# Fetched value rows for 64 tokens of an expert layer, and two passes for 64 more

**Trace summary.** One profiled execution on the slowest core, in us unless ns is written; L12 is line 12 of the kernel. 1 busy time (PEld: TensorE's weight loads), 2 busy tenths in 40 slices (PEclk: granted clock), 3 DMA queues, 4 the chain that ended last, 5 costly groups with the idle time before them and its releaser, 6 DMA issues.

```text
span 3117.4 us, 50269 instructions
## 1 busy us (share of the span) xinstructions
PE 3017.4 (97%) x19492; PEld 2645.2 (85%) x19492; DVE 1927.3 (62%) x4128; ACT 1086.4 (35%) x1488; POOL 522.1 (17%) x295
## 2 busy tenths in 40 slices
PE   7989899999999999999999979999999999999998
PEld 4965559999999998888888868999999998888886
DVE  3875664788785246656656474588787236566566
ACT  3611113435454332222223264334545332222222
POOL 0000000067771000000000000037774000000000
PEclk8999999999999999999999989999999999999999
DMA  6345533777777746666763304667877666667664
GB/s 234 109 162 201 204 122 115 270 176 199 201 191 207 254 153 220 232 206 219 234 204 125 113 31 134 227 173 183 221 168 233 213 203 204 223 203 233 222 205 135
DMA packets 320847, 589.19 MB, mean 189 GB/s; under 512 B 54608, under 2 KB 218576, under 8 KB 316320
## 3 DMA queue, kind: packets, MB, share of 16 engines
q1 hardware_dynamic: 140960, 428.57, 42.6%
q10 hardware_dynamic: 136704, 134.22, 13.1%
q0 software_dynamic: 43008, 23.94, 4.8%
HBM read 482.97 MB, written 103.68 MB: 188 GB/s over the span
## 4 chain that ended last, share of the span: by engine, by line
PE 90%; DVE 5%; DMA 3%; ACT 1%; issue 1%; SPq 0%; DVEq 0%; ACTq 0%
PE ps L1192 34%; PE ps L590 14%; PE ps L591 14%; PE ps L592 14%; PE ps L1168 3%; DMA ring<-in_ada 2%; DVE arena L1608 2%; PE ps L563 1%; PE ps L651 1%; PE ps L700 1%; PE ps L1141 1%; PE ps L682 1%; PE ps L767 1%; PE ps L617 0%; PE ps L619 0%
## 5 line engine op out<-in xcount | busy, mean ns | idle before, releaser
L1608 DVE TENSOR_TENSOR w_lo<-ring,w_hi 128x1024 fp32r<-128x1024 f32 x576 | 702.5, 1222 | 416.2 <-ACT w_hi L1261 415.6
L590 PE MATMUL ps<-hT_hi,w_hi 128*128 128x384 f32 x2576 | 869.7, 338 | 1.1 <-ACT arena L1537 1.1
L591 PE MATMUL ps<-hT_lo,w_hi 128*128 128x384 f32 x2576 | 860.7, 334 | 0.0
L592 PE MATMUL ps<-hT_hi,w_lo 128*128 128x384 f32 x2384 | 796.9, 334 | 0.0
L1261 ACT ACTIVATE w_hi<-ring 128x1024 fp32r<-128x1024 f32 x378 | 400.1, 1060 | 954.1 <-PE ps L592 782.5
L1192 PE MATMUL ps<-w_hi,ga_hi 128*128 128x512 f32 x1512 | 596.5, 395 | 0.0
L1192 PE MATMUL ps<-w_hi,ga_lo 128*128 128x512 f32 x1512 | 596.5, 395 | 0.0
L1192 PE MATMUL ps<-w_lo,ga_hi 128*128 128x512 f32 x1512 | 596.5, 395 | 0.0
L2413 POOL DMA_INDIRECT g_dram<-arena x256 | 494.9, 1933 | 296.2 <-DVE arena L2245 160.3
L590 PEld LDWEIGHTS ps<-hT_hi,w_hi 128*128 128x128 f32 x2576 | 483.5, 188 | 4.0 <-issue 3.5
L591 PEld LDWEIGHTS ps<-hT_lo,w_hi 128*128 128x128 f32 x2576 | 483.8, 188 | 0.5
(11 more groups left out here) (325 smaller groups left out, 2238.6 us busy)
## 6 DMA issues: line engine op xcount, KB each, us to landing
ring<-in_u SPq DMA_DIRECT2D x256, 512.0 KB
ring<-in_v SPq DMA_DIRECT2D x256, 512.0 KB
ring<-in_ada SPq DMA_DIRECT2D x96, 512.0 KB
act_dram<-arena SPq DMA_DIRECT2D x256, 192.0 KB
arena<-g_dram ACTq DMA_DIRECT2D x32, 1536.0 KB, 10.2
arena<-act_dram ACTq DMA_DIRECT2D x32, 1536.0 KB, 16.7
g_dram<-arena ACTq DMA_DIRECT2D x32, 1024.0 KB
ring<-in_mix_in SPq DMA_DIRECT2D x42, 512.0 KB
```

Of the source, the lines that this page charges most:

```text
L590: pe.matmul(out, hi[:, c, :], hT_hi[:, c, :], start=(c == 0), stop=False)
L591: pe.matmul(out, hi[:, c, :], hT_lo[:, c, :], start=False, stop=False)
L592: mm = pe.matmul(out, lo[:, c, :], hT_hi[:, c, :], start=False, stop=(c == DC - 1))
L1608: return dve.tensor_tensor(out, a, b, op)
```

**Old kernel.**

- median time: 3111.28 us
- profiled execution's time, span: 3119.38 us, 3117.4 us
- TensorE matmul busy: 3017.4 us (97%)
- VectorE busy: 1927.3 us (62%)
- ScalarE busy: 1086.4 us (35%)
- GpSimd busy: 522.1 us (17%)
- DMA traffic: 589.19 MB, mean 189 GB/s
- chain that ended last: PE 90%, DVE 5%, DMA 3%
- of it, value stage's matmuls (L1192): 34%

**Computes.**

```python
def block(x):
    q = (x @ w_q).reshape(n, P_HEADS, 2, P_QDIM // 2)
    s = jnp.einsum('nhjd,hjkd->nhjk', q, sub_keys).astype(jnp.float32)
    sv, si = lax.top_k(s, P_TOPK)
    ...
    tv, ti = lax.top_k(cand, P_TOPK)
    eidx = jnp.take_along_axis(cidx, ti, axis=-1)
    gate = jax.nn.softmax(tv, axis=-1).astype(x.dtype)
    u = u_tab[eidx]
    act = jax.nn.gelu(jnp.einsum('nhkd,nd->nhk', u, x), approximate=False)
    return jnp.einsum('nhk,nhkd->nd', gate * act, v_tab[eidx])
```

**Patch.** The first 64 tokens (near) leave the dense value product. GpSimd fetches, 128 (token, choice) pairs at a time, the chosen activations (from act_dram) and value rows (128 rows of 4 KB from V); two partitions hold one token, so 64 fetches of each per layer cover 64 tokens x 128 choices. VectorE adds weight x row to v_sum, one row fetch after V tile 14 + floor(7c/4). The dense gates and activations have 320 tokens. The other 64 tokens (far) of the first tile have their high and low part side by side as one stationary block of 128 columns, multiplied in two passes (with w_hi and w_lo). At the end ScalarE copies that block's result, and four small-matrix products (fold) add the halves of v_sum and of the copy into banks 6 and 7, ahead of the third token tile. Only the far tokens are scattered: 64 indirect transfers per layer instead of 128. VectorE's loop over the stage is unrolled.

```diff
+GATHERED = 64
+DENSE = T - GATHERED
+PER_ROW = P * GATHERED // P
+VSLOTS = 4
+GATHER_AT = {14 + c * 7 // 4: c for c in range(PER_ROW)}
...
+                def v_products(t, nb, n, hi, lo, first=False, last=False):
...
+                    cs = slice(nb * 512, (nb + 1) * 512)
+                    parts = ga_parts[:, n % 2]
+                    if t == 0:
+                        pairs = [(parts[:, 0:P], hi), (parts[:, 0:P], lo)]
+                    else:
+                        high_, low_ = (parts[:, at:at + P] for at in (t * P, T + (t - 1) * P))
+                        pairs = [(high_, hi), (high_, lo), (low_, hi)]
+                    for q, (l_, r_) in enumerate(pairs):
+                        mm = pe.matmul(ps[:, 2 * t + nb, :], l_, r_[:, cs], start=(first and q == 0),
+                                       stop=(last and q == len(pairs) - 1), skip_group_check=True)
+                    return mm
...
+                def fold(nb, w):
+
+                    src = (v_sum, ps_copy)[w]
+                    return pe.matmul(ps[:, 6 + nb, :], folds[:, 64 - 64 * w:192 - 64 * w], src[:, 512 * nb:512 * nb + 512],
+                                     start=(w == 0), stop=(w == 1), skip_group_check=True)
...
+                pe.wait_ge(folds_ready, layer + 1)
+                pe.wait_ge(rows_summed, PER_ROW * (layer + 1))
+                for nb in range(2):
+                    fold(nb, 0)
                 for t in range(NT):
                     for n in (NJ - 2, NJ - 1):
...
+                    if t == 1:
+                        for nb in range(2):
+                            pe.wait_ge(tile0_copied, 2 * layer + nb + 1)
+                            mm = fold(nb, 1)
+                        mm.then_inc(rows_done, 2)
...
+                    act.dma_start(gtile[:, b], g_dram[GATHERED // GBLK:, :, bass.ds(m * GJ, GJ), :].rearrange("b i j t -> i b (j t)"))\
+                    act.dma_start(atile[:, b], act_dram[bass.ds(m * GJ, GJ), :, GATHERED:T].rearrange("j i t -> i j t")).then_inc(g_in[b], 16)
...
-                    residual(2 * layer + 1, k, nb, t, 2 * t + nb)
+                    residual(2 * layer + 1, k, nb, t, 2 * t + nb if t else 6 + nb)
...
+                    dve.tensor_copy(ga_parts[:, k % 2, 64:T], ga[:, k % 2, :]).then_inc(ga_high, 1)
                     dve.wait_ge(ga_high, (n + 1) + r * 2 * GJ)
+                    tt(ga_parts[:, k % 2, T:2 * DENSE], ga[:, k % 2, 64:DENSE], ga_parts[:, k % 2, P:T].bitcast(F32), ALU.subtract)
+                    tt(ga_parts[:, k % 2, 0:64], ga[:, k % 2, 0:64], ga_parts[:, k % 2, 64:P].bitcast(F32), ALU.subtract).then_inc(ga_ready, 1)
...
+                def add_row(c):
+
+                    n = PER_ROW * layer + c
+                    if c % 8 == 0:
+                        dve.wait_ge(act_gathered, 16 * (n + 8))
+                        some = slice(c, c + 8)
+                        tt(row_w[:, some], act_got[:, some], to_gather[:, 0, some], ALU.mult).then_inc(row_w_ready, 1)
+                        dve.wait_ge(row_w_ready, n // 8 + 1)
+                    dve.wait_ge(v_gathered[c % VSLOTS], 16 * (n // VSLOTS + 1))
+                    src, w = v_rows[:, c % VSLOTS, :], row_w[:, c:c + 1]
+                    if c == 0:
+                        ins = dve.tensor_scalar(v_sum, src, w, None, ALU.mult)
+                    else:
+                        dve.wait_ge(rows_summed, n)
+                        ins = dve.scalar_tensor_tensor(v_sum, src, w, v_sum, ALU.mult, ALU.add)
+                    ins.then_inc(rows_summed, 1)
...
+                for r in range(NJ // (2 * GJ)):
                     for j in range(2 * GJ):
                         gated(j, r)
+                        if 2 * GJ * r + j in GATHER_AT:
+                            add_row(GATHER_AT[2 * GJ * r + j])
...
+            def gather_rows(layer):
+
+                for i in range(ASLOTS):
+                    pool.wait_ge(act_stored[i], 16 * (NJ * (layer + 1) // ASLOTS))
+                for c in range(PER_ROW):
+                    n = PER_ROW * layer + c
+                    if c % 8 == 0:
+                        for k in range(c, c + 8):
+                            pool.indirect_dma_start(act_got[:, k:k + 1], None, act_flat,
+                                                    bass.IndirectOffsetOnAxis(to_gather[:, 2, k:k + 1].bitcast(U32), 0)).then_inc(act_gathered, 16)
+                    if n >= VSLOTS:
+                        pool.wait_ge(rows_summed, n - VSLOTS + 1)
+                    pool.indirect_dma_start(v_rows[:, c % VSLOTS, :], None, A[f"v{layer}"].rearrange("j i d -> (j i) d"),
+                                            bass.IndirectOffsetOnAxis(to_gather[:, 1, c:c + 1].bitcast(U32), 0)).then_inc(v_gathered[c % VSLOTS], 16)
```

More of the change, by code:

```diff
@@ L274, in build @@
         gstage = area(4096, 2, P, GBLK)
-        gtile = area(0, 2, NBLK, GJ * GBLK)
+        gtile = area(0, 2, DENSE // GBLK, GJ * GBLK)
         eq = area(8192, LOOK * 64).bitcast(BF16).rearrange("p (u m) -> p u m", u=LOOK)
@@ L279, in build @@
         sc = [area(15360 + 2048 * t, 16, P) for t in range(NT)]
-        atile = area(15360, 2, GJ, T)
+        atile = area(15360, 2, GJ, DENSE)
         act_out = area(21504, ASLOTS, T)
@@ L284, in build @@
         SM = 24960
-        ga_hi = sb_at("ga_hi", [P, 2, T], abase, 26912)
-        ga_lo = sb_at("ga_lo", [P, 2, T], abase, 26912 + 2 * T)
+        ga_parts = sb_at("ga_parts", [P, 2, 2 * DENSE], abase, 26912)
+        chosen_of = area(28192, 3, P)
+        to_scatter = area(28576, 2, GATHERED)
+        to_gather = area(28704, 3, PER_ROW)
+        v_rows = area(6144, VSLOTS, D)
+        act_got = area(SM, PER_ROW)
+        row_w = area(SM + 64, PER_ROW)
+        v_sum = area(21504, D)
+        ps_copy = area(22528, D)
+        folds = area(23552, 192)
         w_hi = sb_at("w_hi", [P, WB, D], abase, 28928)
-        ga = xnf[:, 2048:2048 + 2 * T].rearrange("p (k t) -> p k t", k=2)
+        ga = xnf[:, 2048:2048 + 2 * DENSE].rearrange("p (k t) -> p k t", k=2)
         sv = area(SM, 16, TOPK)
@@ L300, in build @@
         sel3 = area(SM + 1544, 3, 128)
-        sc_gate = [area(10496 + 256 * t, TOPK, NH) for t in range(SCATTERED)]
-        sc_at = [area(10624 + 256 * t, TOPK, NH).bitcast(U32) for t in range(SCATTERED)]
         zeros = area(24192, 256)
-        sc_tok = area(24448, 4)
+        sc_tok = area(24448, 5)
         gsum = area(SM + 1928, 2, 8)
-        fin_g = area(8192, D)
+        fin_g = area(10240, D)
         cand = xnf[:, 0:NH * CANDS].rearrange("p (h c) -> p h c", h=NH)
@@ L406, in build @@
         scattered = sem("scattered")
+        chosen_moved = sem("chosen_moved")
+        act_gathered = sem("act_gathered")
+        v_gathered = [sem(f"v_gathered{i}") for i in range(VSLOTS)]
+        row_w_ready = sem("row_w_ready")
+        rows_summed = sem("rows_summed")
+        folds_ready = sem("folds_ready")
+        tile0_done = sem("tile0_done")
+        tile0_copied = sem("tile0_copied")
         selT_ready = sem("selT_ready")
@@ L1189, in v_tile @@
                         for nb in range(2):
[L1190 to L1193, removed]
+                            mm = v_products(t, nb, n, hi, lo, first)
                     mm.then_inc(multiplied, 1)
+                def fold(nb, w):
+                    src = (v_sum, ps_copy)[w]
+                    return pe.matmul(ps[:, 6 + nb, :], folds[:, 64 - 64 * w:192 - 64 * w], src[:, 512 * nb:512 * nb + 512],
+                                     start=(w == 0), stop=(w == 1), skip_group_check=True)
                 g0 = at + NJ
@@ L1207, in peer @@
                         pe.wait_ge(ga_ready, NJ * layer + n + 1)
-                        ts = slice(t * P, (t + 1) * P)
                         for nb in range(2):
[L1210 to L1213, removed]
+                            mm = v_products(t, nb, n, hi, lo, last=(n == NJ - 1))
                         if t == NT - 1:
                             mm.then_inc(multiplied, 1)
-                        elif n == NJ - 1:
-                            mm.then_inc(rows_done, 1)
+                        elif t == 0 and n == NJ - 1:
+                            mm.then_inc(tile0_done, 1)
+                    if t == 1:
[3 more added lines that the diff above has]
+                        mm.then_inc(rows_done, 2)
             def proj_base(layer):
@@ L1508, in load_tiles @@
                 def load_tiles(m, b):
-                    act.dma_start(gtile[:, b], g_dram[:, :, bass.ds(m * GJ, GJ), :].rearrange("b i j t -> i b (j t)"))\
+                    act.dma_start(gtile[:, b], g_dram[GATHERED // GBLK:, :, bass.ds(m * GJ, GJ), :].rearrange("b i j t -> i b (j t)"))\
                        .then_inc(g_in[b], 16)
-                    act.dma_start(atile[:, b], act_dram[bass.ds(m * GJ, GJ)].rearrange("j i t -> i j t")).then_inc(g_in[b], 16)
+                    act.dma_start(atile[:, b], act_dram[bass.ds(m * GJ, GJ), :, GATHERED:T].rearrange("j i t -> i j t")).then_inc(g_in[b], 16)
```

(48 more changed lines are left out.)

**Predicted.** The prediction took TensorE as the limit in the value stage, with added work fitting beside it: 3111 - 118 (matmuls) + 13 (layer ends) + 6 (stalls) = 3012 us, range 2994 to 3065.

**Outcome.** New time over old: 0.9679, so faster.

The changed kernel takes 3011.89 us (median of 4 runs, 3008.88 to 3017.62) against 3112.28 us (4 runs of the kernel before beside it): a ratio of 0.9679, 95% interval 0.9661 to 0.9697. The profiled execution took 3014.44 us, its span is 3012.6 us.

What follows compares the result with a forecast made beforehand.

Steps and rivals of the forecast that it cites:

- 118 us less: Value stage, TensorE: 16 matmuls a tile instead of 18, 0.46 us a tile over 2 x 128 tiles, all on the path.
- the step that could have failed: Value stage: the added work on VectorE, GpSimd and the transfers must fit under the new tile of 3.70 us.
- the 6 us put aside for stalls: Value stage: a few us allowed because transfers would be nearly full, 3.5 us in 3.70; 6 in the sum.
- VectorE's four operations: Value stage, per tile: they sum to 2.69 us before and were estimated at 2.5 with 320 columns.
- A row addition: VectorE, value stage: a weighted row of 128x1024 at about 1.22 us, like w_lo, on four tiles of seven.
- the prediction's sum: VectorE, value stage: 2.5 us of operations plus 0.7 us of row additions on average, 3.2 us a tile, below 3.70.
- A fetch: GpSimd: 128 gathers per layer at 1.93 us each, 247 us, spread over some 110 tiles or 400 us; should keep pace.
- The transfers: Value stage, the narrow place: 2.8 us a tile, less about 0.2, plus 0.93 for gathered rows: 3.5 us in 3.70.
- The rate of 323 GB/s: Weight queue: 428.57 MB in 42.6% of the span; used to price gathered rows at 0.93 us a tile.
- The prediction's rival: Value stage: rows at half the weight queue's rate, transfers 4.5 us against 3.70, 170 us more; slower overall given 0.07.
- 13 us for both layers: Layer's end: about 2.8 us lost once a layer, plus 4 us more for four fold matmuls.
- the first tile's late residual: Layer's end: the first tile's residual waits for the second tile and a fold; about 2.8 us lost once a layer.

**Why the prediction was right.**

**The main cause: 256 matmuls fewer in each layer's value stage, on an engine that is the limit there.** 3012 us were forecast and 3011.89 measured. The prediction took a matmul at 0.231 us, 16 instead of 18 a tile, and so 118 us less over 256 tiles. In the trace 2268 matmuls took 527.04 us before (0.2324 us each), and the same 126 tiles, with 2016 matmuls, take 469.02 and 469.75 us after, about 58 us less a layer. With a third pass for the first token tile put back, and everything else of the change kept, the 126 tiles took 527.05 us and the kernel 3129.9 us: 118 us more than the changed kernel's 3011.9.

**The added work is hidden.** This was the step that could have failed. With all fetches and row additions left out the kernel took 3010.3 us, and in 420 us of the second layer's value stage TensorE issued 1809 matmuls with and without them. By the traces the fetches and additions cost 0.53 and 1.26 us a layer; the 6 us put aside for stalls were too much.

**The terms of that step.** VectorE's four operations were taken to shrink from 2.69 to 2.5 us with 320 columns; they now sum to 2.67 us, since the low part is now made in two operations (0.426 and 0.218 us instead of 0.558). A row addition was taken at 1.22 us and takes 1.28. VectorE has room for both: it is busy for 0.83 of the stage, 3.1 us a tile of 3.72, where the prediction's sum was 3.2 (rows of VectorE overlap a little, so that sums of their durations overstate). A fetch was taken to hold GpSimd for 1.93 us, by the scatters; issuing a row fetch takes 0.97 us, and GpSimd waits for buffers.

**The transfers.** Forecast at 3.5 of 3.70 us a tile (0.95), they measure 0.91 of a 100 us stretch at 314 GB/s, 3.4 of 3.72 us. The rate of 323 GB/s, worked out from the weight queue's share of the span, was too low for a limit: with every row fetched twice, into two spare rows in turn, the stage moves 342 to 370 GB/s at shares near 1. The queue of GpSimd's transfers holds 83.00 MB in 9.3% of 3012.6 us with the fetches and 15.80 MB in 2.9% of 3011.6 us without, so 67.2 MB took 280.2 - 87.3 = 193 us of all 16 engines, 348 GB/s. The prediction's rival, rows at half the weight queue's rate and so 3175 us, did not come about for that reason. It was the right rival: with the row bytes doubled in this way the kernel took 3100.7 us, over four fifths of the gain lost. The Trainium skill (DMA: Bandwidth & Descriptors, Specifications) gives about 358 GB/s as the HBM limit of one core and 435 GB/s as that of the fabric; the doubled fetch lies about the first and far from the second. Where it passes the first (up to 370 GB/s), the measurement decides, with the shares' own error of some per cent.

**The layer's end.** The prediction took 13 us for both layers: 2.8 us for the first tile's late residual and 4 us for the four fold matmuls, which add the halves of the first tile's result, each layer. The folds take 1.72 + 1.73 us. Between TensorE's last value matmul and the end, 10.24 us were left before; now 3012.6 - 2997.07 = 15.5 us are left from the last fold, in which the third token tile's 12 matmuls (2.8 us) lie, so 2.5 us more. That is 6 us a layer on the chain, 12 in both; the run with the third pass put back confirms it, with 5.92 us more than the kernel before from the start of its second value stage to the end. But with the folds taken out each layer became only 3.0 to 3.1 us shorter. In part that is VectorE, which then ends last: in the second layer TensorE waited 1.1 us for it ahead of the last tile, and in the first layer the residual began only when VectorE had made the low parts (w_lo) of the last tiles. The rest of the gap stays open. The kernel as a whole took 3000.9 us then, 11.0 less by the medians and 12.0 by the traces; 5.9 of these lie ahead of the first value stage and between the two, where nothing was changed, so they are not the folds'.

**The sum by the traces.** The span is 104.8 us shorter: 52.97 us in the first layer's stage with its end, 52.35 in the second's, and the rest 0.5 us longer (the first: from the first value matmul to the next layer's first projection, 1684.18 - 1138.40 before, 1630.00 - 1137.19 after). Per layer: 256 x 0.2324 = 59.5 us of matmuls gained; 3.45 us of folds, 2.5 us of late residual and about 1.2 us of waits given back. The medians, 100.4 us apart, say the same within the scatter of the runs (3008.9 to 3017.6 us after, 3111.0 to 3114.8 before). That the forecast meets the median to 0.1 us is luck: the terms were right to a few microseconds (118 forecast against 119.0 by the traces for the matmuls, 13 against 11.9 for the layer ends, 6 against 1.8 for the stalls), and the runs scatter by more than that.

**What to carry to other kernels.**

Where an engine is busy for all of a stage, read its unit price there from the count in a window (432 matmuls in 100 us) and not from the mean duration of its rows (395 ns, since matmuls overlap); the gain is count times that price, and everything else is only asked whether it fits beside it. Price the added work per step of the limiting engine, for each engine and for the transfers, and see which comes nearest: here the transfers at 0.91 and VectorE at 0.83 of 3.72 us. As an estimate from these rows, the same exchange for another 64 tokens (12 matmuls, 2.8 us a tile) would ask for about 4 us of the transfers and 3.5 us of VectorE, so both would hold TensorE up, the transfers more; no run tried it. An experiment that doubles a cost can add a wait of its own: look at the chain of waits before reading its time.

**What the runs showed of the hardware that was not expected.**

- An indirect transfer that scatters 4-byte elements with an add held GpSimd for 1.93 us in the kernel before and 1.89 in the changed one; an indirect fetch of 128 rows of 4 KB from DRAM for 0.97 us, and of 128 single elements for 1.20 us (means between 2700 and 2900 us; 1.03 and 1.18 us over the whole run).
- A queue's MB over its share of the span (323 GB/s for the weights) is no ceiling: in the doubled fetch all queues together moved up to 370 GB/s.
- In both layers of the changed kernel ScalarE and VectorE stood still once, for 5.4 and 4.0 us, some 16 us into the stage, behind something that the trace does not name ("another core or an unknown queue", 5 us of the chain), and went on at the same moment; TensorE waited 1.3 us in all for VectorE after it, in two waits. The kernel before and the run without fetches show no such wait, every run with fetches shows one or more. What it is stays open.
- Two fold matmuls of plain fp32 operands show as four records in 1.72 us, 0.86 us for 512 columns, against 0.232 us for one on fp32r operands.
